# Handing the states between chunks from GpSimd to VectorE from scan step 88 on

### What is the reference?

```python
# per core: L = 2048 tokens, D = 1024, 32 state-space groups, 64 complex states each, 8 heads x 3 patterns
h = rms_norm(x, norm_w)
u_a, z_a, q, k, v, z_b, g = split(h @ w_in)
q, k = rope(rms_norm(q)), rope(rms_norm(k))
attn = softmax-weighted sum over three dilated bands of band_attention(q, k, v)
y_b = (attn * silu(z_b)) @ w_proj_attn
# two directions; each: x_t = a * x_{t-1} + B u_t (complex), y_t = Re(C x_t)
y_s = gelu(scan_forward(u_a) + scan_backward(u_a) + D * u_a)
val, gate = split(y_s @ w_glu + b_glu)
y_a = (val * sigmoid(gate) * silu(z_a)) @ w_proj_ssm
mix = sigmoid(g_a) * y_a + sigmoid(g_b) * y_b
out = x + mix @ w_out
```

### Which lines change?

Up to step 87 GpSimd makes all states as before. At step 88 it makes the last state between two odd ones, and from there on only the three operations of the chain, without the casts into `SX`. Those forty odd states stay in a ring of sixteen (`NEWR`, before eight), and VectorE takes them four at a time in the last attention pass (`late_states`): it casts them into `SX`, multiplies, and adds the states between. GpSimd waits for VectorE before it writes a place of the ring again. Eleven transfers that cast weights move from just before the scan and from its first steps to between the output factors, which GpSimd makes before the scan; the remaining ones move to earlier steps. Some waits follow the new counters, and two small semaphores are joined with others.

```diff
+KD = 88
...
         for n in range(16 - NCA):
+            if n:
+                store_WA(2 + (n > 5), (n - 1) % 5) if n < 11 else w_in_cols(wza_d, 512, 512, "c_wa3")
             dst, c1, f1, c2, f2 = output_factors((NCA + n) // 2)[n % 2]
...
-        for blk in range(3):
-            store_WA(2, blk)
...
         for k in range(128):
-            if k in (3, 8):
-                store_WA(2, 3 + k // 8)
-            if k == 13:
-                w_in_cols(wza_d, 512, 512, "c_wa3")
-            if k in (17, 21, 25, 29, 33):
-                store_WA(3, (k - 17) // 4)
-            if k == 37:
+            if k == 10:
                 rows(wglu_d, "w_glu", "c_late")
...
-            prd, tot, new = M.PRD[k % 2], M.SUM[k % 2], M.NEWR[:, i]
-            pre, toe, between = M.PRE[k % 2], M.SUE[k % 2], M.SX[:, :, :, 2 + 2 * k]
+            prd, tot, new = M.PRD[k % 2], M.SUM[k % 2], M.NEWR[:, i if k < KD else k % 16]
+            even = 0 < k <= KD
+            if even:
+                p = (k + k // KD) % 2
+                pre, toe, between = M.PRE[p], M.SUE[p], M.SX[:, :, :, 2 + 2 * k]
...
             gt(prd[:], M.M16[:], both, ALU.mult).then_inc(S("scan_p"), 1)
-            if k:
+            if even:
+                if k == KD:
+                    G.wait_ge(S("even_x"), KD - 1)
                 gt(pre[:], M.M8[:], both, ALU.mult).then_inc(S("even_p"), 1)
-            if i == 0 and b:
+            if i == 0 and b and k <= KD:
                 odd_states(b - 1)
...
+            if k == KD + 1:
+                G.wait_ge(S("even_x"), KD)
+            elif k == KD + 8:
+                G.wait_ge(S("conv"), KD // 8)
+            elif k >= KD + 16 and k % 4 == 0:
+                G.wait_ge(S("late_x"), (k - KD - 16) // 4 + 1)
             gt(new, tot[:], prd[:, :, :, 1], ALU.add).then_inc(S("scan_x"), 1)
...
-        odd_states(15)
...
                 if kind == "yf" and gb == 0:
-                    T.wait_ge(S("conv"), 12 if blk == 0 else 16)
-                    T.wait_ge(S("even_x"), 95 if blk == 0 else 127)
+                    T.wait_ge(S("conv"), KD // 8)
+                    T.wait_ge(S("even_x"), KD)
+                    T.wait_ge(S("late_x"), 2 if blk == 0 else 10)
...
+        def late_states(j):
+
+            k = KD + 4 * j
+            V.wait_ge(S("scan_x"), k + 4)
+            st = M.NEWR[:, k % 16:k % 16 + 4]
+            n = 4 if j < 9 else 3
+            V.tensor_copy(out=M.SX[:, :, :, 3 + 2 * k:10 + 2 * k:2], in_=st.rearrange("p s g r -> p g r s"))
...
+            tt(M.EVP[:, 0:n], M.M8[:].unsqueeze(1).broadcast_to([128, n, 32, 2, 2]),
+               st[:, 0:n].unsqueeze(3).broadcast_to([128, n, 32, 2, 2]), ALU.mult).then_inc(S("late_p"), 1)
+            V.wait_ge(S("late_p"), 2 * j + 1)
+            tt(M.EVS[:, 0:n], M.EVP[:, 0:n, :, :, 0], M.EVP[:, 0:n, :, :, 1], ALU.add).then_inc(S("late_p"), 1)
+            V.wait_ge(S("late_p"), 2 * j + 2)
+            between = M.SX[:, :, :, 4 + 2 * k:4 + 2 * k + 2 * n - 1:2]
+            tt(between, between, M.EVS[:, 0:n].rearrange("p s g r -> p g r s"), ALU.add).then_inc(S("late_x"), 1)
+
         for hp in range(4):
             for t in range(NG + 2):
...
                 if hp == 3 and 2 <= t < 10:
                     k_evac(t - 2)
+                if hp == 3 and t >= 4 and (t % 2 == 0 or t == 21):
+                    late_states(t // 2 - 2 if t < 21 else 9)
```

More of the change, by code:

```diff
@@ L231, in build @@
     M.SUM = [sb("SUM%d" % i, SCAN + 1024 + 256 * i, [128, 32, 2], F32) for i in range(2)]
-    M.NEWR = sb("NEWR", SCAN + 1536, [128, 8, 32, 2], F32)
+    M.NEWR = sb("NEWR", SCAN + 1536, [128, 16, 32, 2], F32)
+    M.EVP = sb("EVP", VA0 + 16384, [128, 4, 32, 2, 2], F32)
+    M.EVS = sb("EVS", TMP + 6656, [128, 4, 32, 2], F32)
     M.PRE = [sb("PRE%d" % i, SCAN + 3584 + 512 * i, [128, 32, 2, 2], F32) for i in range(2)]
@@ L278, in build @@
     M.CT = sb("CT", SCAN + 4608, [128, 2, 32, 16], F32)
-    M.BBk = sb("BBk", SCAN + 5120, [128, 2, 32, 16], BF16)
+    M.BBk = sb("BBk", SCAN + 5632, [128, 2, 32, 16], BF16)
     M.Kall = [sb("Kall%d" % i, VA0 + 1920 * i, [16, 4, 15, 16], BF16) for i in range(8)]
@@ L384, in sync_program @@
                 Y.dma_start(out=M.wrow[blk:blk + 1, 64 * half:64 * half + 64], in_=dr[nm].unsqueeze(0)).then_inc(S("d_wqk"), 16)
-        Y.dma_start(out=M.ropeb[:], in_=dr["c_rope"]).then_inc(S("d_rope"), 16)
+        Y.dma_start(out=M.ropeb[:], in_=dr["c_rope"]).then_inc(S("d_wqk"), 16)
         for i in range(9, 16):
@@ L445, in load_za @@
             elif n == 10:
-                Y.wait_ge(S("conv"), 16)
+                Y.wait_ge(S("late_x"), 10)
             elif n == 14:
@@ L641, in odd_states @@
             G.tensor_copy(out=M.SX[:, :, :, 3 + 16 * b:18 + 16 * b:2],
-                          in_=M.NEWR[:].rearrange("p s g r -> p g r s")).then_inc(S("conv"), 1)
+                          in_=M.NEWR[:, 0:8].rearrange("p s g r -> p g r s")).then_inc(S("conv"), 1)
         prev = M.zst[:]
         for k in range(128):
-            if k in (3, 8):
-                store_WA(2, 3 + k // 8)
-            if k == 13:
-                w_in_cols(wza_d, 512, 512, "c_wa3")
-            if k in (17, 21, 25, 29, 33):
-                store_WA(3, (k - 17) // 4)
-            if k == 37:
+            if k == 10:
                 rows(wglu_d, "w_glu", "c_late")
-            if k == 42:
+            if k == 18:
                 rows(wps_d, "w_proj_ssm", "c_late")
-            if k == 47:
+            if k == 26:
                 rows(wpa_d, "w_proj_attn", "c_late")
-            if k in (52, 57, 62, 67):
-                i = (k - 52) // 5
+            if k in (34, 42, 50, 58):
+                i = (k - 34) // 8
                 w_in_cols(wg_d[i], (4096, 5120, 4608, 5632)[i], 512, "c_late")
-            if k == 72:
+            if k == 66:
                 rows(wo_d, "w_out", "c_late")
             b, i = divmod(k, 8)
-            prd, tot, new = M.PRD[k % 2], M.SUM[k % 2], M.NEWR[:, i]
-            pre, toe, between = M.PRE[k % 2], M.SUE[k % 2], M.SX[:, :, :, 2 + 2 * k]
+            prd, tot, new = M.PRD[k % 2], M.SUM[k % 2], M.NEWR[:, i if k < KD else k % 16]
[3 more added lines that the diff above has]
+                pre, toe, between = M.PRE[p], M.SUE[p], M.SX[:, :, :, 2 + 2 * k]
             both = prev.unsqueeze(2).broadcast_to([128, 32, 2, 2])
@@ L679, in gpsimd_program @@
             G.wait_ge(S("scan_t"), k + 1)
-            if i == 0 and b:
+            if i == 0 and b and k < KD:
                 G.wait_ge(S("conv"), b)
+            if k == KD + 1:
[4 more added lines that the diff above has]
+                G.wait_ge(S("late_x"), (k - KD - 16) // 4 + 1)
             gt(new, tot[:], prd[:, :, :, 1], ALU.add).then_inc(S("scan_x"), 1)
-            if k:
+            if even:
                 G.wait_ge(S("even_t"), k)
@@ L773, in tensor_program @@
                 if i == LAG:
-                    T.wait_ge(S("lri"), 1)
-                    T.wait_ge(S("dt"), 1)
+                    T.wait_ge(S("lri"), 2)
                     T.wait_ge(S("bias"), 1)
                     T.wait_ge(S("braw"), 2)
-                    T.wait_ge(S("d_wqk"), 96)
+                    T.wait_ge(S("d_wqk"), 112)
                     T.transpose(ps[3][:, 0:2], M.wrow[:], identf[0:2, 0:2]).then_inc(S("w_tr"), 1)
@@ L1285, in scalar_program @@
                 A.wait_ge(S("glu_mm"), 2 * n + 2)
+                if n == 1:
+                    A.wait_ge(S("late_x"), 10)
                 if n >= 2:
@@ L1353, in norm_weights @@
         def norm_weights():
-            V.wait_ge(S("d_rope"), 16)
-            V.wait_ge(S("d_wqk"), 96)
+            V.wait_ge(S("d_wqk"), 112)
             for k in range(2):
@@ L1370, in vector_program @@
         V.tensor_copy(out=M.LRI[:], in_=ps[0][:, 0:64].rearrange("p (a g) -> p a g", a=2)).then_inc(S("lri"), 1)
-        V.tensor_copy(out=M.DT[:], in_=ps[0][:, 64:96]).then_inc(S("dt"), 1)
+        V.tensor_copy(out=M.DT[:], in_=ps[0][:, 64:96]).then_inc(S("lri"), 1)
         V.wait_ge(S("lri"), 1)
         V.tensor_scalar(out=M.LRI[:, 0, :], in0=M.LRI[:, 0, :], scalar1=-1e-4, scalar2=None, op0=ALU.min).then_inc(S("lri"), 1)
-        V.wait_ge(S("lri"), 2)
+        V.wait_ge(S("lri"), 3)
         tt(M.ZZ[:, 2, :], M.LRI[:, 0, :], M.LRI[:, 0, :], ALU.mult).then_inc(S("zm"), 1)
@@ L1380, in vector_program @@
         V.reciprocal(out=M.ZZ[:, 2, :], in_=M.ZZ[:, 2, :]).then_inc(S("zm"), 1)
-        V.wait_ge(S("dt"), 1)
+        V.wait_ge(S("lri"), 2)
         tt(M.E1[:], M.LRI[:], M.DT[:].unsqueeze(1).broadcast_to([128, 2, 32]), ALU.mult).then_inc(S("zm"), 1)
@@ L1500, in k_evac @@
             tt(M.Kall[u][:, :, 7, :], pbw[:, :, 7, :], M.Ktmp[u % 2][:], ALU.add).then_inc(S("kall"), 1)
+        def late_states(j):
[4 more added lines that the diff above has]
+            V.tensor_copy(out=M.SX[:, :, :, 3 + 2 * k:10 + 2 * k:2], in_=st.rearrange("p s g r -> p g r s"))
+            if j:
+                V.wait_ge(S("late_x"), j)
+            else:
```

(3 more changed lines are left out.)

### What did one profiled run look like?

How to read it: one execution, slowest core, us unless ns; L and a number is a source line. 1 busy time by engine, 2 the same in 40 slices (tenths; PEclk the granted TensorE clock), 3 DMA queues, 4 the chain that set the end, 5 groups by cost and what they waited for, 6 DMA issues and landing times.

```text
span 827.6 us, 18489 instructions; the slowest of 8 cores (811.6 to 827.6 us)
## 1 busy us (share of the span) xinstructions
PE 702.8 (85%) x5707; PEld 403.0 (49%) x5785; DVE 506.2 (61%) x885; ACT 411.7 (50%) x838; POOL 479.1 (58%) x935
## 2 busy tenths in 40 slices
PE   1546899899897998899879878599998998998986
PEld 1433556445555655555545556257443443443432
DVE  2589769896899689768947534831833333342442
ACT  4588664776678478767844646315421120220220
POOL 0099999996999999999999999800000000000000
PEclk9999999999999999999969999957999999999999
DMA  5957537416374359588922742427500502304204
GB/s 154 251 171 165 52 37 118 167 59 86 50 104 91 37 82 140 118 128 95 162 105 86 116 142 83 151 78 234 200 1 29 175 0 77 128 0 118 87 1 152
DMA packets 108663, 87.45 MB, mean 106 GB/s; under 512 B 78336, under 2 KB 93016, under 8 KB 106712
## 3 DMA queue, kind: packets, MB, share of 16 engines
q1 hardware_dynamic: 80088, 65.27, 28.8%
q0 software_dynamic: 25504, 16.52, 15.8%
q10 hardware_dynamic: 2976, 4.49, 1.6%
HBM read 83.66 MB, written 33.54 MB: 142 GB/s over the span
## 4 chain that ended last, share of the span: by engine, by line
PE 42%; issue 27%; POOL 17%; DVE 6%; DMA 4%; ACT 2%; SPq 0%; ACTq 0%; DVEq 0%; POOLq 0%
PE ps L312 42%; POOL PRD L510 8%; POOL SUM L510 2%; POOL SX L510 2%; DVE xnb L1318 2%; POOL NEWR L510 1%; POOL SUE L510 1%; DMA xin<-x 1%; DMA ldt<-ssm_log_dt 1%; POOL PRE L510 1%; POOL wa_d L500 1%; DVE ps L1312 1%; DMA out<-xres 1%; DMA xres<-x 1%; DVE nst L1325 0%
## 5 line engine op out<-in xcount | busy, mean ns | idle before, releaser
L312 PE MATMUL ps<-WA,xnT 128*128 128x512 bf16 (+1 forms) x987 | 148.4, 301 | 26.5 <-DVE qbf L1312 17.9
L312 PEld LDWEIGHTS ps<-WA,xnT 128*128 128x128 bf16 x1024 | 77.0, 99 | 90.5 <-issue 40.6
L312 PE MATMUL ps<-xnT,wg 128*128 128x512 bf16 x502 | 115.1, 379 | 0.5
L1305 ACT ACTIVATE sga<-ps,bias 128x512 f32<-128x512 f32 x32 | 22.0, 687 | 135.8 <-PE ps L312 135.7
L312 PEld LDWEIGHTS ps<-xnT,wg 128*128 128x128 bf16 x512 | 49.9, 98 | 60.7 <-issue 0.4
L1245 ACT ACTIVATE PT<-ps 128x1024 bf16<-128x1024 f32 (+2 forms) x64 | 61.2, 956 | 36.6 <-PE ps L312 36.5
L1312 DVE TENSOR_TENSOR PT<-PT,s_band 128x1024 bf16<-128x1024 bf16 (+2 forms) x64 | 52.7, 824 | 35.6 <-ACT PT L1245 35.4
L510 POOL TENSOR_TENSOR SX<-SUE,PRE 128x64 bf16<-128x64 f32 x127 | 66.6, 525 | 0.3 <-POOL NEWR L510 0.2
L312 PE MATMUL ps<-QKT 64*128 64x128 bf16 (+3 forms) x624 | 49.8, 287 | 19.8 <-ACT PT L1245 16.0
L312 PE MATMUL ps<-wo,mixT 128*128 128x512 bf16 x252 | 55.7, 379 | 10.9 <-DVE mixT L1312 10.7
L510 POOL TENSOR_TENSOR PRE<-M,NEWR 128x128 f32<-128x128 f32 x127 | 64.6, 509 | 0.0
(11 more groups left out here) (191 smaller groups left out, 1494.0 us busy)
## 6 DMA issues: line engine op xcount, KB each, us to landing
xin<-x SPq DMA_DIRECT2D x16, 512.0 KB, 6.7
xres<-x SPq DMA_DIRECT2D x16, 512.0 KB, 4.4
out<-xres SPq DMA_DIRECT2D x16, 512.0 KB, 5.1
VA<-vtok SPq DMA_DIRECT2D x64, 64.0 KB, 4.7
wg_d<-w_in POOLq DMA_DIRECT2D x4, 1024.0 KB, 10.9
za_d<-zas ACTq DMA_DIRECT2D x16, 256.0 KB, 2.2
zal<-za_d SPq DMA_DIRECT2D x16, 256.0 KB, 3.1
wg<-wg_d SPq DMA_DIRECT2D x4, 1024.0 KB, 13.5
```

What stands on the lines that cost most here:

```text
L312: return T.matmul(out, lhsT, rhs, start=start, stop=stop, skip_group_check=True)
L1305: A.activation(out=M.sga[n % 2][:], in_=pt[:], func=AF.Sigmoid, bias=M.bgate[:, k:k + 1]).then_inc(S(kind), 1)
```

### How fast was the old version?

| | before |
|---|---|
| time, median of 3 runs | 832.94 us |
| the profiled execution's own time | 828.99 us |
| its span, slowest core | 827.6 us |
| spans of the eight cores | 811.6 to 827.6 us |
| PE busy | 702.8 us (85%) |
| DVE busy | 506.2 us (61%) |
| ACT busy | 411.7 us (50%) |
| POOL busy | 479.1 us (58%) |
| share of the chain that ended last | PE 42%, issue 27%, POOL 17%, DVE 6% |

### Did it help?

New time over old: 1.0062, so slower.

The changed kernel takes 834.70 us (median of 20 runs); the kernel before, run as often beside it, takes 829.84 us. The ratio is 1.0062, with a 95% interval of 1.0043 to 1.0081. The forecast was 820 us, between 808 and 833. In some executions of every kernel here the cores of one die show a lower granted clock and take longer; the ratios leave them out, and the stages of a profile taken in one are read from cores 4 to 7 alone.

A forecast was written before the change was run, and what follows sets the result against it. It took GpSimd's chain of 128 scan steps, which TensorE's second block awaits, as the bound: -3.9 (wait) - 13 (clock) + 4 (VectorE's batches), about -13 us, from 833 to 820 us, between 808 and 833.

The forecast's parts named there:

- the late scan cost its wait and a half clock behind it: TensorE before the second block: no work for 3.9 us, then 32 us of matmuls at clock 0.50, both from the late scan.
- the 13 us of clock and the 3.9 us of wait: Second block on TensorE: wait of 3.9 us removed; full clock shrinks 32 us by up to 16, counted as 13.
- I charge 4 us: End of last attention pass: VectorE's last two batches, each some 2 us, directly before the first block's evacuations, add 4 us.
- The reason given for the charge: VectorE has little idle time from 440 us, and the last two batches stand directly before the first block's evacuations.
- the step of the chain: GpSimd's last forty scan steps: 1.8 us each with VectorE at work instead of 2.6, about 31 us off the scan.
- strongest counter-case: Last attention pass: VectorE stalls on unready states, masks behind it; clock falls, costing some 20 us, saving 4: 849 us.
- A term left out: the casts: GpSimd's scan: eight casts leave at 0.87 us each, another 7 us; 6.35 us idle before the scan about pays for them.

### Why the forecast of a gain was wrong

**The main cause.** The change puts VectorE's last two batches of four states directly between the last mask of attention and the first evacuation of the first output block, VectorE's first copy of its results out of TensorE's buffer. That distance grew from 5.4 to 10.4 us on average: to 7.2 or 7.3 us on the three cores where the states were ready, to 8.3 us on one that waited 0.9 us, and to between 12.5 and 13.7 us on the four where VectorE had to wait for GpSimd's scan ahead of both batches. TensorE waited 2.6 to 6.6 us for the evacuations, against 0.6 to 1.0 us before, and its clock fell: the first block ran at 0.50 to 0.67 on all eight cores where it had run at 1.00. With these two batches alone moved behind the evacuations the ratio to the kernel before is 0.9986 (0.9929 to 1.0042), where the change has 1.0062 (1.0043 to 1.0081), and the first block is back at full clock on all eight cores. With the weight casts in their old place the same move takes the ratio from 1.0058 (1.0012 to 1.0104) to 0.9963 (0.9934 to 0.9993).

**Right: the late scan cost its wait and a half clock behind it.** The forecast said that TensorE waits for the scan ahead of the second block and runs that block at the lower level because of it. With 32 of the 128 scan steps left out and no other work changed the ratio is 0.9858 (0.9819 to 0.9897), and the second block is at full clock on all eight cores. The kernel before shows it from core to core: on the five cores with the half clock TensorE waited 1.7 to 8.5 us for the scan, on the other three 0.9 us or not at all. The wait isn't the only way to the half clock, though: after the change seven of eight cores have the second block at full clock, and the eighth runs it at 0.54 without any wait for the scan. Why is not shown.

**Right in kind, too large: the 13 us of clock and the 3.9 us of wait.** They were read from one core, the slowest, and counted as if all were like it. Three of eight cores had no half clock at the second block before, and one still has it after. On average the second block to its last gated product went from 52.8 to 47.4 us, and the stage ahead of it from 31.2 to 27.8: 8.8 us, not 17. Where the half clock goes, it is 11 us: 57 us on the cores that had it, 46 on those that had not. In the time of the slowest core the short scan gained 11.8 us.

**The step that failed: "I charge 4 us" for the batches.** The forecast charged the two batches ahead of the first block with their own work, some 2 us each. A batch took 2.0 to 2.8 us, so that is not what went wrong. What was missed is what these two wait for and what they hold up. By the forecast's own times the scan was to end near 497 us and the first evacuation stood at 497.6 us; the last batch needs the last state, so there was no room for it. The distance to the first evacuation grew by 5.0 us, the block's evacuations by 2.0 us through the clock, 7.0 us in all. Neither is caught later, since behind them stand four products with the gate, of which the last three each wait 3.4 to 5.7 us for a transfer into a single buffer that the product before frees. The reason given for the charge was misread as well: the forecast says that VectorE has little idle time from 440 us, but on core 6 it was busy for 33.4 of the 60 us up to 500, and the batches ahead of the last two lengthened that pass by 1.0 us only.

**A term mis-sized: the step of the chain.** The forecast took 1.8 us for a step of the three chained operations beside a busy VectorE; it is 1.89 to 1.94 us on the eight cores. The scan's last step begins at 499.0 us on core 6 and between 496.4 and 509.0 us on all cores, not in time for the last batches on five of eight. The stall that the forecast named as its strongest counter-case did come, but at the last two batches, not at the masks.

**A term left out: the casts.** The forecast let idle time of GpSimd before the scan pay for the eleven transfers that cast weights, which now stand between GpSimd's output factors, and put them at nothing. It paid for GpSimd only. VectorE makes output factors too at that time: its share took 19.9 us on every core before and 24.2 to 24.6 us after. TensorE waits for the copy `Bex` that VectorE makes next. On core 6 the waits of TensorE between 136 and 200 us after the change say so (0.7 us for the same wait before):

```profile
PE ps L315 <- DVE Bex L1466: 5.4, 1, 5.4
```

From the last input tile to the first mask it takes 119.0 us on average instead of 113.9. With the casts back in their old place and nothing else altered that is 113.7 to 113.8 us again (cores 4 to 7), but the time stays at 1.0058 (1.0012 to 1.0104) of the kernel before, since VectorE then waits longer for the scan, 3.9 and 3.3 us ahead of the last two batches on core 4. With the casts alone moved in the kernel before the ratio is 0.9989 (0.9954 to 1.0025): they lose 4.6 us early, and the second block gives it back. So the casts are a real loss early on, but not what decides the end.

**The sum as it came out.** In means over the eight cores: 8.8 us won at the second block and ahead of it (16.9 forecast), 7.0 us lost at the first block (4 forecast), 5.1 us lost to the casts (nothing forecast), and 2.9 us lost in the four passes of attention (nothing forecast): 1.0 in the last, which holds the first eight batches, and 1.9 in the others, whose cause no run shows.

**What stays open.** The kernel with the casts back and the two batches moved is 0.4% faster than before, but keeps little of the 1.4% that the short scan shows. Eight batches are still in its last pass (67.3 us against 65.2), and two cores still had the first block at half clock. On these two TensorE had waited 2.9 and 3.5 us for a mask that stood behind a batch waiting for the scan; a third core waited 3.5 us and kept 0.97. No run separates these shares.

### What carries over to other kernels?

When work is taken from an engine that ends late and given to one that serves the critical chain, look at where each piece lands: the piece directly ahead of the next stage's first evacuation passes its own work, and whatever it waits for, on to TensorE and may cost its clock as well. Here the same piece a few microseconds later filled a wait for a transfer and cost nothing that the trace shows. Read a gain from a clock stage on all cores, not on the slowest alone. Idle time of one engine pays for moved work only if no other engine works beside it in that stage.

### What did the hardware show that was not expected?

VectorE's output factors were slowed by GpSimd's new order of work: 24.1 to 24.6 us with the casts alone moved, 19.9 us on cores 4 to 7 with the casts alone back. With a cast between its factors, GpSimd's own operations went faster and VectorE's beside them slower. POOL and DVE timelines of core 6 after:

```profile
134.56 0.83 POOL L504 DMA_DIRECT2D wa_d<-w_in  x1
135.36 1.27 POOL L514 TENSOR_TENSOR SCG<-CT,pwr 128x576 f32<-128x576 f32 x1
136.55 1.26 POOL L514 TENSOR_TENSOR SCG<-CT,pwi 128x576 f32<-128x576 f32 x1
```

```profile
135.34 3.09 DVE L1322 TENSOR_TENSOR SC<-CT,pwn 128x576 f32<-128x576 f32 x1
138.35 1.95 DVE L1322 TENSOR_TENSOR SC<-CT,pwr 128x576 f32<-128x576 f32 x1
```

and of core 6 before:

```profile
137.69 1.73 POOL L510 TENSOR_TENSOR SCG<-CT,pwr 128x576 f32<-128x576 f32 x1
```

```profile
140.14 1.78 DVE L1312 TENSOR_TENSOR SC<-CT,pwn 128x576 f32<-128x576 f32 x1
```

Before, both engines' multiplications take 1.5 to 1.8 us side by side; after, two of GpSimd's take 1.27 and 1.26 us, near the 1.22 us that they take before the change while VectorE only copies from `ps`, and VectorE's one stretches over both, 3.09 us. The Trainium skill, "SBUF — State Buffer", section "Who interferes with whom", says that a VectorE instruction with two inputs in SBUF contends with a GpSimd instruction that reads SBUF, and that whichever comes first holds the pair of ports for its whole instruction. The rows after agree with it in part: one engine is hardly slowed and the other waits. But VectorE's 3.09 us begin at 135.34 us, ahead of GpSimd's 135.36, so they don't show that the first to start wins, and before the change both engines were slowed about alike. That the cast changes who comes first is argued from these rows, not shown.

The casts' traffic also slows others: the transfers of `szb`, which ScalarE waits for, land after 4.4 us in the middle on core 4 with the change, after 1.9 us before, and after 1.9 us again with the casts alone back.
